# Where the norm weights are applied ahead of the K, V and Q projections of a fused two-layer decoder

**Profiler page.** How to read it: one execution, slowest core, us unless ns; L and a number is a source line. 1 busy time by engine, 2 the same in 40 slices (tenths; PEclk the granted TensorE clock), 3 DMA queues, 4 the chain that set the end, 5 groups by cost and what they waited for, 6 DMA issues and landing times.

```text
span 1742.6 us, 34122 instructions; the slowest of 8 cores (1713.5 to 1742.6 us)
## 1 busy us (share of the span) xinstructions
PE 1268.8 (73%) x11490; PEld 974.0 (56%) x11490; DVE 856.5 (49%) x1975; ACT 748.9 (43%) x1198; POOL 695.7 (40%) x892
## 2 busy tenths in 40 slices
PE   2899899963687876873578778778636888888553
PEld 2788788852565655652345545545435666666442
DVE  2566576666222222323377777977552223222277
ACT  2554344431242332333377666766412333333253
POOL 3000423234333333324577576764242333332362
PEclk9999899975898898995778888988758999999866
DMA  9998897984799899979885655435847899999795
GB/s 166 238 151 198 147 142 121 171 145 118 174 249 219 201 240 203 245 203 206 166 137 112 125 125 131 79 68 117 148 160 191 200 249 256 250 249 239 201 320 202
DMA packets 108973, 316.19 MB, mean 181 GB/s; under 512 B 36669, under 2 KB 47293, under 8 KB 98260
## 3 DMA queue, kind: packets, MB, share of 16 engines
q0 software_dynamic: 58800, 179.70, 59.0%
q1 hardware_dynamic: 50004, 134.33, 23.0%
HBM read 566.13 MB, written 163.58 MB: 419 GB/s over the span
## 4 chain that ended last, share of the span: by engine, by line
PE 39%; DMA 25%; DVE 16%; issue 10%; POOL 5%; ACT 3%; DVEq 1%; POOLq 0%; ACTq 0%; SPq 0%
DMA sb_arena<-wcat,sb_o_rw 11%; PE psb L1031 10%; PE psb L691 6%; PE psb L1055 6%; DMA sb_wov<-wcat,sb_o_rw 5%; PE psb L1376 3%; PE psb L388 3%; DMA ys<-sb_yh 3%; DMA sb_y<-ys,sb_slot 2%; PE psb L994 2%; PE psb L703 2%; PE psb L1427 2%; DMA sb_arena<-w_in 2%; POOL sb_xq L1290 1%; DVE sb_rp L1559 1%
## 5 line engine op out<-in xcount | busy, mean ns | idle before, releaser
L1140 DVE TENSOR_TENSOR sb_hd<-psb,sb_sil 128x256 bf16<-128x256 f32 (+1 forms) x128 | 58.6, 458 | 468.6 <-PE psb L1031 458.0
L691 PE MATMUL psb<-sb_xnA,sb_arena 128*128 128x256 bf16 (+1 forms) x1728 | 203.0, 279 | 22.3 <-DVE sb_xnA L795 12.2
L691 PEld LDWEIGHTS psb<-sb_xnA,sb_arena 128*128 128x128 bf16 x1728 | 169.4, 104 | 46.0 <-issue 23.5
L1055 PE MATMUL psb<-sb_arena,sb_hd 128*128 128x512 bf16 (+1 forms) x640 | 168.6, 394 | 0.6 <-ACT sb_yo L1102 0.3
L1031 PEld LDWEIGHTS psb<-sb_xT,sb_arena 128*128 128x128 bf16 x2048 | 144.4, 99 | 25.0 <-issue 24.3
L1031 PE MATMUL psb<-sb_xT,sb_arena 128*128 128x160 bf16 x2048 | 156.4, 236 | 0.0
L1098 ACT ACTIVATE sb_yh<-psb 32x1024 f32<-32x1024 f32 x64 | 64.9, 1014 | 196.0 <-PE psb L1055 184.8
L1031 PE MATMUL psb<-sb_xU,sb_arena 128*128 128x128 bf16 x1024 | 81.8, 253 | 82.7 <-DMA sb_arena<-wcat,sb_o_rw 82.7
L156 POOL DMA_INDIRECT sb_xo<-xs,sb_o_rx x64 | 65.8, 1028 | 172.9 <-PE psb L994 141.5
L1031 PEld LDWEIGHTS psb<-sb_xU,sb_arena 128*128 128x128 bf16 x1024 | 76.2, 116 | 96.7 <-issue 95.7
L1088 ACT ACTIVATE sb_sil<-psb 128x256 f32<-128x256 f32 (+1 forms) x128 | 52.7, 412 | 159.0 <-PE psb L1031 158.6
(11 more groups left out here) (212 smaller groups left out, 2898.2 us busy)
## 6 DMA issues: line engine op xcount, KB each, us to landing
wb<-wcat POOLq DMA_DIRECT2D x99, 512.0 KB, 9.6
sb_arena<-wb SPq DMA_DIRECT2D x33, 1024.0 KB, 18.3
ys<-sb_ym SPq DMA_DIRECT2D x64, 512.0 KB, 13.9
sb_arena<-wcat POOLq DMA_DIRECT2D x31, 1024.0 KB, 15.7
sb_arena<-wb SPq DMA_DIRECT2D x33, 512.0 KB, 15.0
sb_xg<-xs SPq DMA_DIRECT2D x64, 256.0 KB, 14.1
sb_arena<-wcat POOLq DMA_DIRECT2D x31, 512.0 KB, 14.2
xs<-sb_zrow SPq DMA_DIRECT2D x1, 10240.0 KB, 119.6
```

Source lines behind the costliest of these rows:

```text
L691: mm = nc.tensor.matmul(ph(bank, half, n), lhsT=wcol(j, c, part), rhs=xn[ti % 2][:, c, :n], start=(c == 0), stop=(c == NCH - 1))
L1055: mm = nc.tensor.matmul(ps[0:b - a, (bank + half) * 512:(bank + half + 1) * 512], lhsT=hd[G % 2][:, f, a:b], rhs=w_[:, col:col + 512], sta ...
L1140: nc.vector.tensor_tensor(out=hd[G % 2][:, :, 0:n], in0=ps[:, 1536:1536 + 2 * n].rearrange("p (f x) -> p f x", f=2), in1=sil[G % 2][:, :, ...
```

**Old kernel.**

| what | us |
|---|---|
| median of 3 runs (lowest, highest) | 1744.78 (1744.69, 1749.31) |
| the profiled execution's own time | 1744.42 |
| its span on the slowest core, core 7 | 1742.6 |
| spans of the eight cores | 1713.5 to 1742.6 |
| busy on core 7: PE, DVE, ACT, POOL | 1268.8, 856.5, 748.9, 695.7 |

**Reference program.**

```python
def rms_norm(x, g):
    y = x * lax.rsqrt(jnp.mean(x * x, axis=-1, keepdims=True) + NORM_EPS)
    return y * g

# layer 0: h += ShortConv(RMSNorm(h)); h += HierMoE(RMSNorm(h))
k, v = jnp.split(rms_norm(h, kv_norm_g) @ w_kv, 2, axis=-1)     # 1024 -> 256 + 256
k = rope(k)
q = rope(rms_norm(h, attn_norm_g) @ w_q)                        # 1024 -> 1024
h = h + sliding_window_attention(q, k, v) @ w_o                 # window 128, with sinks
h = h + hierarchical_moe(rms_norm(h, ffn_norm_g[1]), ...)
# final rms_norm
```

**Change tried.** K, V and Q matrices are loaded as float32 into buffers that are not yet in use (x32, OT, QA/QB) on SyncE's queue, where before GpSimd's queue cast them on the way. VectorE multiplies the K and V matrices by the K/V norm weight, ScalarE multiplies the Q matrix by the Q norm weight, and both write bf16. Then one bf16 tile xb = h times rstd, made by VectorE in two halves and held in two buffers, feeds all three projections. xk, xq and the float32 product in x32 are gone from these steps, with their waits.

```diff
-        def dispatch_dve(l, d, i, B, gi, xk_read=0, xq_read=0):
+        def dispatch_dve(l, d, i, B, gi):
...
-                dve.wait_ge(S("xk"), xk_read)
-                dve.wait_ge(S("xq"), xq_read)
...
-                xk = sb(st, "xk", [128, NCH, TW], BF16)
-                xq = sb(st, "xq", [128, NCH, TW], BF16)
+                xb = [sb(st, "xb%d" % i, [128, NCH, TW], BF16) for i in range(2)]
                 rp = [sb(st, "rp%d" % i, [128, TW], F32) for i in range(4)]
-                QA = [sb(st, "QA%d" % i, [128, 4, TW], BF16) for i in range(2)]
-                QB = [sb(st, "QB%d" % i, [128, 4, TW], BF16) for i in range(2)]
-                OT = [sb(st, "OT%d" % i, [128, NCH, TW], BF16) for i in range(2)]
+                QQ = sb(st, "QQ", [128, 4, 4, TW], BF16)
+                QA, QB = [QQ[:, i, :, :] for i in range(2)], [QQ[:, 2 + i, :, :] for i in range(2)]
+                OO = sb(st, "OO", [128, 2, NCH, TW], BF16)
+                OT = [OO[:, i, :, :] for i in range(2)]
+                raw = [x32.rearrange("p c x -> p (c x)"), OO[:, :, :, :].rearrange("p a c x -> p (a c x)").bitcast(F32),
+                       QQ[:, :, :, :].rearrange("p a c x -> p (a c x)").bitcast(F32)]
...
+                FOLD_AT = (7, 9, 10, 12)
...
-                def XH(e, ti, hf):
+                def XB_dve(ti, hf):
                     t0, n = tiles[ti]
                     c_ = slice(hf * 4, hf * 4 + 4)
-                    e.wait_ge(S("rsK"), ti + 1)
-                    e.wait_ge(S("xk"), 8 * ti)
-                    e.wait_ge(S("xq"), 8 * (ti - 1))
-                    if ti >= 5:
-                        e.wait_ge(S("logits"), tile_id(1, ti - 5) + 1)
-                        e.wait_ge(S("xnb"), 2 * tile_id(1, ti - 5) + 2)
-                    e.eng.tensor_tensor(out=x32[:, c_, :n], in0=h[:, c_, t0:t0 + n],
-                                            in1=rstd[:, :n].unsqueeze(1).to_broadcast([128, 4, n]), op=ALU.mult).then_inc(S("xh"), 1)
-
-                def XQ(e, ti, hf):
-                    n = tiles[ti][1]
-                    e.wait_ge(S("proj"), last_rope(ti - 1) + 1)
-                    e.wait_ge(S("xh"), 2 * ti + hf + 1)
-                    for c in range(hf * 4, hf * 4 + 4):
-                        e.eng.tensor_scalar(out=xq[:, c, :n], in0=x32[:, c, :n], scalar1=gains[:, 3, c:c + 1], scalar2=None,
-                                                op0=ALU.mult).then_inc(S("xq"), 1)
+                    dve.wait_ge(S("rsK"), ti + 1)
+                    nc.vector.tensor_tensor(out=xb[ti % 2][:, c_, :n], in0=h[:, c_, t0:t0 + n],
+                                            in1=rstd[:, :n].unsqueeze(1).to_broadcast([128, 4, n]), op=ALU.mult).then_inc(S("xb"), 1)
+
+                def FOLD_dve(i):
+                    name, w3 = (("rawk", wk3), ("rawv", wv3))[i]
+                    dve.wait_ge(S(name), 16)
+                    nc.vector.tensor_tensor(out=w3, in0=raw[i].rearrange("p (c d) -> p c d", c=NCH),
+                                            in1=gains[:, 2, :].unsqueeze(2).to_broadcast([128, NCH, 256]), op=ALU.mult).then_inc(S("foldkv"), 1)
+
+                def FOLD_act(q):
+                    act.wait_ge(S("rawq%d" % q), 16)
+                    for c in (2 * q, 2 * q + 1):
+                        nc.scalar.activation(out=wq3[:, c, :], in_=raw[(q + 2) % 3][:, 1024 * (c % 2):1024 * (c % 2) + 1024], func=AF.Copy,
+                                             scale=gains[:, 3, c:c + 1]).then_inc(S("foldq"), 1)
 
                 def stream_pool():
                     gather_y(0)
                     gather_y(1)
                     load_cs(0)
                     load_cs(1)
-                    nc.gpsimd.dma_start(out=flat[:, 16384:18432], in_=wk_d[:]).then_inc(S("wk"), 16)
-                    nc.gpsimd.dma_start(out=flat[:, 18432:20480], in_=wv_d[:]).then_inc(S("wv"), 16)
                     gather_y(2)
-                    for i in range(2):
-                        nc.gpsimd.dma_start(out=flat[:, 4096 * i:4096 * i + 4096], in_=wq_d[:, 4096 * i:4096 * i + 4096]).then_inc(S("wq"), 16)
                     gather_y(3)
...
-                        for ti, hf in part_at(k, 7, 2, 2):
-                            XH(pool, ti, hf)
-                        for ti, hf in part_at(k, 9, 2, 2):
-                            XQ(pool, ti, hf)
...
+                    sp.wait_ge(S("yb0"), 16)
+                    nc.sync.dma_start(out=raw[0], in_=wk_d[:]).then_inc(S("rawk"), 16)
+                    sp.wait_ge(S("yb1"), 16)
+                    nc.sync.dma_start(out=raw[1], in_=wv_d[:]).then_inc(S("rawv"), 16)
+                    for q in range(4):
+                        if q in (1, 2):
+                            sp.wait_ge(S("foldkv"), q)
+                        if q == 3:
+                            sp.wait_ge(S("foldq"), 2)
+                        nc.sync.dma_start(out=raw[(q + 2) % 3], in_=wq_d[:, 2048 * q:2048 * q + 2048]).then_inc(S("rawq%d" % q), 16)
...
-                    pe.wait_ge(S("wv"), 16)
-                    pe.wait_ge(S("xk"), 8 * ti + 8)
+                    pe.wait_ge(S("foldkv"), 2)
+                    pe.wait_ge(S("xb"), 2 * ti + 2)
...
-                            pe.wait_ge(S("wk"), 16)
-                            pe.wait_ge(S("xk"), 8 * ti + 8)
+                            pe.wait_ge(S("foldkv"), 1)
+                            pe.wait_ge(S("xb"), 2 * ti + 2)
                             wait_bank4(use4[("k", ti)])
-                            PROJ_pe(ti, wk3, xk, 0)
+                            PROJ_pe(ti, wk3, xb[ti % 2], 0)
                         for ti in tiles_at(k, 11):
                             VPROJ_pe(ti)
                         for ti, i in part_at(k, 12, 4):
-                            pe.wait_ge(S("wq"), 32)
-                            pe.wait_ge(S("xq"), 8 * ti)
+                            pe.wait_ge(S("foldq"), 8)
                             wait_bank4(use4[("q", ti, i)])
-                            PROJ_pe(ti, wq3, xq, 256 * i)
+                            PROJ_pe(ti, wq3, xb[ti % 2], 256 * i)
...
-                def XH_act(ti, hf):
-                    n = tiles[ti][1]
-                    act.wait_ge(S("xh"), 2 * ti + hf + 1)
-                    for c in range(hf * 4, hf * 4 + 4):
-                        nc.scalar.activation(out=xk[:, c, :n], in_=x32[:, c, :n], func=AF.Copy, scale=gains[:, 2, c:c + 1]).then_inc(S("xk"), 1)
...
-                            act.wait_ge(S("xh"), 2 * ti)
+                            act.wait_ge(S("xb"), 2 * ti)
                             RS_act("K", ti, rstd, 6, tiles[ti][1])
-                        for ti, hf in part_at(k, 8, 2, 0):
-                            XH_act(ti, hf)
+                        if k in FOLD_AT:
+                            FOLD_act(FOLD_AT.index(k))
...
-                            act.wait_ge(S("proj"), k_rope(ti - 1) + 1 if ti else 0)
-                            act.wait_ge(S("vproj"), ti)
-                            SQ_act("K", xk, t0, n, 0, NCH)
+                            act.wait_ge(S("proj"), last_rope(ti - 2) + 1 if ti > 1 else 0)
+                            act.wait_ge(S("vproj"), ti - 1)
+                            SQ_act("K", xb[ti % 2], t0, n, 0, NCH)
...
+                    if ti == 1:
+                        dve.wait_ge(S("foldq"), 8)
...
+                        if k in (4, 6):
+                            FOLD_dve(k // 2 - 2)
                         for ti, hf in part_at(k, 7, 2, 0):
-                            if ti < 2:
-                                XH(dve, ti, hf)
-                        for ti, hf in part_at(k, 9, 2):
-                            if ti < 2:
-                                XQ(dve, ti, hf)
+                            XB_dve(ti, hf)
                         for d in range(NT - 1):
-                            tr = min(d + 4, NT - 1)
-                            dispatch_dve(1, d, k - 8 * (d + 1) - 34, B, 4, 8 * tr + 8, 8 * tr)
+                            dispatch_dve(1, d, k - 8 * (d + 1) - 34, B, 4)
                     dve.wait_ge(S("proj"), last_rope(NT - 1) + 1)
                     dve.wait_ge(S("vproj"), NT)
                     dve.wait_ge(S("logits"), 17)
```

More of the change, by code:

```diff
@@ L1386, in VPROJ_pe @@
                         for c in range(NCH):
-                            mm = nc.tensor.matmul(ph(4, bi), lhsT=xk[:, c, 128 * bi:128 * bi + 128], rhs=wv3[:, c, :],
+                            mm = nc.tensor.matmul(ph(4, bi), lhsT=xb[ti % 2][:, c, 128 * bi:128 * bi + 128], rhs=wv3[:, c, :],
                                                   start=(c == 0), stop=(c == NCH - 1))
@@ L1443, in SSK_pe @@
                     pe.wait_ge(S("zadd"), 2 * blocks(ti)[-1] + 2)
-                    SS_pe(xk, 6, tiles[ti][1], 0, NCH).then_inc(S("ssK"), 1)
+                    SS_pe(xb[ti % 2], 6, tiles[ti][1], 0, NCH).then_inc(S("ssK"), 1)
                 def stream_pe():
```

**Forecast.** No engine was taken as full; waits passing between all four engines set a tile's cadence, some 50 us. From 1744.8 us, 20 us in the stream stage and 5 us at the start came off: 1720 us, range 1699 to 1739.

**Outcome.** Faster: a run takes 2.7% less time than it did.

The kernel got faster by almost twice what was forecast. Its median is 1700.42 us (1692.03 to 1746.93, 9 runs), against 1745.47 us for the kernel before on the same chip. The ratio is 0.9726, with a 95% interval of 0.9702 to 0.9749, which is 47.8 us of 1745.47. The profiled execution took 1702.84 us. In some executions of any of these kernels the cores of one die show a lower granted clock and the time is longer (1746.93 us is one), and the ratios leave them out.

What follows compares the result with a forecast made beforehand.

Steps and rivals of the forecast that it cites:

- 45 us as the most that the change could give: Stream stage, seven tiles that GpSimd serves: 7 x (3.1 + 3.4) us, before any charge for VectorE's new work.
- The xq operations on the chain: Stream stage: about 3.1 us of GpSimd's xq operations stands on the chain in most tiles and goes away.
- GpSimd holds VectorE up: Stream stage: GpSimd's work seems to stretch a VectorE operation from 1.29 to 4.71 us; inferred, priced at 3.4 us a tile.
- VectorE's new products: Stream stage: VectorE, already busiest, gets two 128x1024 products a tile at 1.22 us each, a loss of 20 us.
- Other waits will take some: Stream stage: the steps behind stay and other waits take some of the 25 us left, so 20 is counted.
- the rest of the change: Stream stage: ScalarE also loses its xk operations; no size was given.
- The start: Start of the stream stage: gathering y ahead of the Q matrix ends a 23.22 us wait; 5 us gained after folds.
- The stall on the quarters of the Q matrix: Start: ScalarE's in-order list stalls on late loads; with VectorE limiting every tile, adds 8 us, 1753 us; slower given 0.07.

**Why the prediction was right on the direction and wrong on the size.**

The forecast was 1720 us, 25 us faster, with a range of 1699 to 1739 us and 45 us as the most that the change could give. Measured were 1700.42 us and a gain of 47.8 us, nearly twice the forecast. The ratio of 0.9726, put on the 1744.8 us from which the forecast started, gives 1697 us.

**The main cause.** All of the gain came in the stream stage, 506.9 us before and 459.0 us after, and about half of it came with taking the multiplications by the Q norm weight (xq) off GpSimd. With these alone moved to VectorE the kernel before got 25.0 us faster (18.7 to 31.6 us by the interval). GpSimd works its list in order, so the rotary additions, gathers and routing steps behind xq came late. The rotary addition for the first quarter of the queries shows it (its end behind that of its multiplications, summed over seven tiles, medians of the eight cores): 21.7 us before, 22.0 us with the float32 product alone moved to VectorE, 9.1 us with xq alone moved, and 9.0 us after the change. A second run shows that such lateness costs time although nobody waits for the work itself. With 15.7 us a tile of GpSimd operations that nobody reads added to the changed kernel, this sum rose to 49.5 us, the stage from 459.0 to 502.3 us, and the ratio to the kernel before from 0.9726 to 0.9975. That is a heavier load than the 14 us a tile that the change took off GpSimd, so the run shows the mechanism and not its share. Which of the steps behind xq cost most was not tried. The router's hold on the scratch buffer x32 had no part in it: with its waits put into the changed kernel, the stage took 459.1 us.

**The xq operations on the chain, 3.1 us a tile, 22 us in all: the size fits, the reason only in part.** Moving xq alone gave 25.0 us, although VectorE got 20 us of work by it, which the 22 us left out of account. So some of the agreement is luck. The Q projection's own wait for xq was small, 7.6 us in five waits on core 7. Most of the cost was what stood behind xq in GpSimd's list.

**GpSimd holds VectorE up, 3.4 us a tile, 24 us in all: right as a mechanism.** VectorE's operations ran 41.3 us over their usual length in the stage before, and 9.7 us after. An operation of 168 ns took 4.65 us while two products ran. What it is worth by itself stays open. With the product alone moved to VectorE, the kernel got 12.7 us faster (5.6 to 19.7 us by the interval), and that figure holds three things: the end of the hold-up, GpSimd's shorter list, and the cost of VectorE's new products. The runs do not divide it. The prediction's net for this move was 24 - 20 = 4 us.

**VectorE's new products, charged in full with 2.4 us x 8 = 20 us: this is the step that failed.** The prediction took them off because VectorE was busy 35.8 of 40 us in one window. That was the fullest window; the mean of seven is 29.7 us. In it stood an operation of 4.67 us that takes 0.17 us undisturbed, so 4.5 us of the busy time was VectorE held up by GpSimd. The count was off too, as VectorE made the products of the first two tiles already: 14 new products of 1.22 us are 17 us. In the whole stage VectorE's busy time on core 7 went down, from 337.5 to 323.1 us, with the new products and the folds of K and V in it. Runs that gave VectorE more work show how little the charge holds. With xq alone moved there, the prediction's way of counting gives 22 us less 56 x 0.36 = 20 us, a net of 2 us, and 25.0 us were measured. With product and xq both moved, it gives 22 + 24 - 17 - 20 = 9 us, and 32.0 us were measured.

**"Other waits will take some", counted at 5 us: no run shows such a term.** The gain was larger than the whole sum without it. PE was busy 34.4 of 40 us in the windows after and 30.1 us before, and its granted clock there rose from 0.85 to 0.91. What the clock gave back was not measured by itself.

**The second miss, the rest of the change at no price.** The prediction mentioned that ScalarE loses its xk operations and gave it no price, and it had no term for the two buffers. The kernel with both multiplications on VectorE has GpSimd's list as short as the changed kernel from the third tile on, and its ratio is 0.9818 against 0.9726. So the rest, that is dropping xk (27.3 us busy on ScalarE before) and xq (19.1 us on VectorE in that run), with two buffers for the stream and folded weights, is worth about 16 us by the ratios and 12 us by the stages. The interval of the 0.9818 is 0.9745 to 0.9891, or 13 us either way, so the size is rough. Which part does it was not tried.

**The start, counted as 5 us gained: wrong for tile 1, near by tile 2, which is luck.** The wait for y went, as forecast. But tile 1 started its K projection 49.3 us after the first gather, where it had been 42.7 us. On core 7 ScalarE's list had 8.8 us of folds and 5.5 us of waits for their loads in it, and the squares of tile 1 behind them began 7.8 us later than before. Tile 2 started at 80.5 us instead of about 83 us, because the step from tile 1 to 2 had become 9.4 us shorter. The stall on the quarters of the Q matrix, which the prediction named as part of the way to a slower kernel, did occur, and the rest of the stage made up for it.

In sum, the gain of 47.8 us is made of 12.7 us with the product moved, 19.3 us more with xq moved too, and about 16 us with the rest of the change; by the stages 12.4, 23.1 and 12.4 us. The forecast had 4 us, 22 us and nothing for these three, then took 5 us off and put 5 us on for the start.

**What to carry to other kernels.**

Where several engines are busy for 60 to 90% of the time and pass short waits around, read the list of the slowest one in order of time and look for stretches without a gap. Work there costs what stands behind it, even if nobody waits for the work itself, so GpSimd's busy share of 63 to 77% in the windows before was no slack. And don't charge an engine for new work by its busy time before you know how much of that time it stood behind another engine, and take the mean of many windows rather than the fullest. Here the busy share contained the very stall that the change removed. An added load tells what a wait is worth only when it is as long as the work that it stands for, so sum its records; a median is not enough.

**What the runs showed of the hardware.**

A GpSimd product of 128x1024 float32 from two SBUF tensors took 2.18 us, and VectorE did the same in 1.22 us. The Trainium skill, "Perfetto Trace Analysis", section "Optimizing GPSIMD Operations", advises to prefer other engines where possible, and the trace agrees.

The products held VectorE up far more than the xq multiplications did, although those had GpSimd busy for longer. On core 7 before, VectorE operations that overlap one of the 14 products (31 us busy) ran 25.2 us over their usual length, and those that overlap one of the 56 xq multiplications (67 us busy) and no product 3.2 us. The hold can last through two GpSimd operations in a row: 4.65 us for an operation that takes 168 ns otherwise. The multiplications themselves were drawn out, to 1.20 us on average with a median of 0.94 us.
